# A delta-rule layer's three linears on two float32r terms, three products a step

### What is the reference?

```python
def gdn_project(h, w_in, conv_w, a_log, dt_bias):
    p = h @ w_in                                  # [512, 1024] @ [1024, 4128]
    qkv = jax.nn.silu(centred_depthwise_conv(p[..., :3 * GDN_WIDTH], conv_w))    # 5 taps
    z = p[..., 3 * GDN_WIDTH:4 * GDN_WIDTH]
...
def gdn_out(o, z, norm_g, w_out):
    o = rmsnorm(o, norm_g) * jax.nn.silu(z.reshape(b, l, h, dv))
    return o.reshape(b, l, h * dv) @ w_out        # [512, 1024] @ [1024, 1024]
```

### Which lines change?

A new helper makes two float32r terms of the activations: ScalarE copies, which rounds, and VectorE subtracts the copy from the original. A new linear makes the same two terms of each chunk of weights, in a ring of three, two chunks ahead of the chunk whose bank is being emptied, and multiplies high by high, low by high and high by low. The qkv, z and output linears use it. The raw projection of qkv has two buffers and not 24, and the new linear is unrolled where the old one is a loop.

```diff
--- before.py
+++ after.py
@@ -341,6 +341,106 @@
     psum_free.done(BANKS + chunks)
 
 
+def split_terms(k, src, kc, parts):
+
+    high = k.sig("tt_high")
+    with k.nc.Block() as block:
+        @block.scalar
+        def _(act):
+            for c in range(kc):
+                act.activation(parts[:, 0, c], src[:, c], ACT.Copy).then_inc(high.h, 1)
+
+        @block.vector
+        def _(dve):
+            for c in range(kc):
+                dve.wait_ge(high.h, high.at(c + 1))
+                dve.tensor_tensor(parts[:, 1, c], src[:, c], parts[:, 0, c].bitcast(F32), ALU.subtract)
+    high.done(kc)
+
+
+def linear_split(k, parts, kc, T, n, evac, stream, engine="scalar", after=None, beside=None):
+
+
+    nc = k.nc
+    made, psum_free = k.sig("lin_made"), k.sig("lin_psum_free")
+    high, split = k.sig("px_u_high"), k.sig("px_u_split")
+    groups, chunks = n // BANK, n // P
+    per = BANK // P
+    BANKS, RING, AHEAD = 4, 3, 2
+    wb, loaded = stream.wb, stream.loaded
+    with ExitStack() as ctx:
+        ws = k.sb(ctx, "w_terms", [RING, 2, kc, P], F32R)
+        ps = k.banks(ctx, BANKS)
+
+        def raw(ch):
+            return wb[:, ch // per % 2, :, ch % per * P:ch % per * P + P]
+
+        with nc.Block() as block:
+            @block.sync
+            def _(sp):
+                for g in range(2, groups):
+                    sp.wait_ge(split.h, split.at((g - 1) * per))
+                    stream.fetch(sp, g, g % 2)
+
+            @block.tensor
+            def _(pe):
+                for ch in range(chunks):
+                    pe.wait_ge(split.h, split.at(ch + 1))
+                    pe.wait_ge(psum_free.h, psum_free.at(ch + 1))
+                    r = ch % RING
+                    for c in range(kc):
+                        for w, x in ((0, 0), (0, 1), (1, 0)):
+                            m = pe.matmul(ps[:, ch % BANKS, 0:T], ws[:, r, w, c], parts[:, x, c], start=(c + w + x == 0), stop=(c == kc - 1 and w == 1))
+                    m.then_inc(made.h, 1)
+
+            def high_w(act, ch):
+                if ch < chunks:
+                    act.wait_ge(loaded[ch // per % 2].h, loaded[ch // per % 2].at(DMA_DONE * (ch // (2 * per) + 1)))
+                    if ch >= RING:
+                        act.wait_ge(made.h, made.at(ch - RING + 1))
+                    act.activation(ws[:, ch % RING, 0], raw(ch), ACT.Copy).then_inc(high.h, 1)
+
+            def low_w(dve, ch):
+                if ch < chunks:
+                    dve.wait_ge(high.h, high.at(ch + 1))
+                    dve.tensor_tensor(ws[:, ch % RING, 1], raw(ch), ws[:, ch % RING, 0].bitcast(F32), ALU.subtract).then_inc(split.h, 1)
+
+            def empty(eng, ch):
+                eng.wait_ge(made.h, made.at(ch + 1))
+                evac(eng, ps[:, ch % BANKS, 0:T], ch).then_inc(psum_free.h, 1)
+                if after:
+                    after(eng, ch)
+
+            @block.scalar
+            def _(act):
+                if engine == "scalar":
+                    act.sem_inc(psum_free.h, BANKS)
+                for ch in range(AHEAD):
+                    high_w(act, ch)
+                for ch in range(chunks):
+                    high_w(act, ch + AHEAD)
+                    if engine == "scalar":
+                        empty(act, ch)
+
+            @block.vector
+            def _(dve):
+                if engine == "vector":
+                    dve.sem_inc(psum_free.h, BANKS)
+                for ch in range(AHEAD):
+                    low_w(dve, ch)
+                for ch in range(chunks):
+                    low_w(dve, ch + AHEAD)
+                    if engine == "vector":
+                        empty(dve, ch)
+                    elif beside:
+                        beside(dve, ch, psum_free, psum_free.at(BANKS + 1) + ch)
+    loaded[0].done(DMA_DONE * -(-groups // 2))
+    loaded[1].done(DMA_DONE * (groups // 2))
+    for x in (made, high, split):
+        x.done(chunks)
+    psum_free.done(BANKS + chunks)
+
+
 def linear_tok(k, hT, kc, tiles, out, stream):
 
 
@@ -531,7 +631,7 @@
 
 
 
-def gdn_qkv(k, hT, params, qkvT, raw, stream):
+def gdn_qkv(k, parts, params, qkvT, raw, stream):
 
 
 
@@ -549,7 +649,7 @@
                 dve.sem_inc(freed.h, 1)
 
         def evac(eng, psum, ch):
-            return eng.activation(flat(raw[:, bass.ds(ch, 1), :, 2:SEQ + 2]), spans(psum), ACT.Copy)
+            return eng.activation(flat(raw[:, ch % 2:ch % 2 + 1, :, 2:SEQ + 2]), spans(psum), ACT.Copy)
 
         def convolve(dve, ch, made, value):
             dve.wait_ge(made.h, value)
@@ -557,7 +657,7 @@
             dve.wait_ge(freed.h, freed.at(1) + ch)
             for t in range(5):
                 tap = params[:, bass.ds(ch * 5 + (a0 + t), 1)]
-                src = flat(raw[:, bass.ds(ch, 1), :, t:t + SEQ])
+                src = flat(raw[:, ch % 2:ch % 2 + 1, :, t:t + SEQ])
                 if t == 0:
                     dve.tensor_scalar(acc[:], src, tap, None, ALU.mult).then_inc(tapped.h, 1)
                 else:
@@ -567,7 +667,7 @@
         def squash(eng, ch):
             eng.wait_ge(tapped.h, tapped.at(5) + ch * 5)
             eng.activation(spans(qkvT[:, bass.ds(ch, 1), :].rearrange("p a t -> p (a t)")), acc[:], ACT.Silu).then_inc(freed.h, 1)
-        linear_T(k, hT, DC, TALL, 3 * D, evac, stream=stream, after=squash, beside=convolve)
+        linear_split(k, parts, DC, TALL, 3 * D, evac, stream=stream, after=squash, beside=convolve)
     tapped.done(5 * 24)
     freed.done(24 + 1)
 
@@ -1113,8 +1213,10 @@
                 w_ab = Stream(k, c2, W["gdn_w_in"][:, 4 * D:4 * D + 32], DC, bufs=1)
                 w_qkv = Stream(k, c2, W["gdn_w_in"][:, 0:3 * D], DC)
                 modulated(k, 0, xT, TALL, hT, C("one"), params, mod, "norm1_g", 0, begin=(w_qkv, w_ab))
-                raw = k.sb(c2, "qkv_raw", [24, 2, SEQ + 4])
-                gdn_qkv(k, hT, params, qkvT, raw, w_qkv)
+                raw = k.sb(c2, "qkv_raw", [2, 2, SEQ + 4])
+                parts = k.sb(c2, "h_terms", [2, DC, TALL], F32R)
+                split_terms(k, hT, DC, parts)
+                gdn_qkv(k, parts, params, qkvT, raw, w_qkv)
                 linear_tok(k, hT, DC, 4, ab, w_ab)
             qT, kT, vT = qkvT[:, 0:8, :], qkvT[:, 8:16, :], qkvT[:, 16:24, :]
             normalise_heads(k, qkvT[:, 0:16], 16, TALL, consts, 1.0, lambda h: float(P) ** -0.5 if h < 8 else 1.0)
@@ -1145,17 +1247,19 @@
             zT = k.sb(ctx, "zT", [8, TALL])
             w_z = Stream(k, ctx, W["gdn_w_in"][:, 3 * D:4 * D], DC)
             w_out = Stream(k, ctx, W["gdn_w_out"], 8)
+            parts = k.sb(ctx, "h_terms", [2, DC, TALL], F32R)
             normalise_heads(k, oT, 8, TALL, consts, 1.0 / P, lambda h: PARAMS(params, "gdn_norm_g"), (w_z, w_out))
+            split_terms(k, hT, DC, parts)
 
             def evac_z(eng, psum, ch):
                 return eng.activation(zT[:, bass.ds(ch, 1), :].rearrange("p a t -> p (a t)"), psum, ACT.Silu)
 
             def times_z(dve, ch, made, value):
                 dve.wait_ge(made.h, value)
-                o = oT[:, bass.ds(ch, 1), :]
-                dve.tensor_tensor(o, o, zT[:, bass.ds(ch, 1), :], ALU.mult)
-            linear_T(k, hT, DC, TALL, D, evac_z, stream=w_z, beside=times_z)
-            residual_linear(k, oT, 8, TALL, xT, w_out, mod, 2)
+                dve.tensor_tensor(oT[:, ch], oT[:, ch], zT[:, ch], ALU.mult)
+            linear_split(k, parts, DC, TALL, D, evac_z, stream=w_z, beside=times_z)
+            split_terms(k, oT, 8, parts)
+            residual_linear(k, parts, 8, TALL, xT, w_out, mod, 2, split=True)
 
 
 def rms_heads(k, vT, heads, T, one, gain, width=P):
@@ -1195,7 +1299,7 @@
         s.done(heads)
 
 
-def residual_linear(k, hT, kc, T, xT, stream, mod=None, part=None, x0=0):
+def residual_linear(k, hT, kc, T, xT, stream, mod=None, part=None, x0=0, split=False):
 
     spans = [(0, 0, CTX), (1, CTX, TALL)] if T == TALL else [(1, 0, T)]
 
@@ -1208,7 +1312,7 @@
                 scalar = mod[:, bass.ds(ch + part * DC, 1), vec]
                 m = eng.scalar_tensor_tensor(out=dst, in0=psum[:, a:b], scalar=scalar, in1=dst, op0=ALU.mult, op1=ALU.add)
         return m
-    linear_T(k, hT, kc, T, D, evac, engine="vector", stream=stream)
+    (linear_split if split else linear_T)(k, hT, kc, T, D, evac, engine="vector", stream=stream)
 
 
 def modulated(k, layer, xT, T, out, one, params, mod, gain, part, x0=0, begin=()):
```

### What did one profiled run look like?

The page is one execution under the profiler, slowest core; times in us unless marked ns, Lnnn a source line. Parts: engine busy times, 40 slices in busy tenths (PEclk is TensorE's granted clock), DMA queues, the critical chain, the costliest instruction groups (busy, mean ns, idle before and its releaser), DMA issues. The chain is left out here.

```text
span 4816.8 us, 61078 instructions
## 1 busy us (share of the span) xinstructions
PE 3917.1 (81%) x20597; PEld 2741.0 (57%) x20597; DVE 2315.2 (48%) x5082; ACT 1610.5 (33%) x3031; POOL 170.6 (4%) x148
## 2 busy tenths in 40 slices
PE   5988998986749999999878568999728777777676
PEld 2447997443648888888755457999615422222222
DVE  0435664179956666666535877888253200000001
ACT  1224333022954444444324176666112211111111
POOL 0003332000000000000000000000000000000000
PEclk7978999998979999999989789999857888888878
DMA  7200001051464444444321149998222099999996
GB/s 278 70 0 1 1 1 71 15 212 62 140 196 175 174 174 174 174 174 174 118 100 44 36 124 349 318 317 286 83 105 90 25 408 427 427 428 428 427 427 281
DMA packets 302744, 904.96 MB, mean 188 GB/s; under 512 B 18672, under 2 KB 138736, under 8 KB 277104
## 3 DMA queue, kind: packets, MB, share of 16 engines
q1 hardware_dynamic: 302576, 902.68, 49.7%
HBM read 851.24 MB, written 51.38 MB: 187 GB/s over the span
## 5 line engine op out<-in xcount | busy, mean ns | idle before, releaser
L1685 PE MATMUL pd<-h_parts,u_parts 128*128 128x512 f32 x2048 | 485.3, 396 | 45.4 <-DVE u_parts L1771 45.4
L1698 PE MATMUL po<-act_parts,v_parts 128*128 128x512 f32 x2048 | 484.4, 394 | 10.1 <-DVE v_parts L1776 7.5
L1685 PEld LDWEIGHTS pd<-h_parts,u_parts 128*128 128x128 f32 x2048 | 385.6, 188 | 139.7 <-DVE u_parts L1771 45.6
L2808 PE MATMUL pb<-moe_ring,moe_xs 128*32 128x512 f32 x2048 | 335.2, 761 | 135.8 <-DMA moe_ring<-in_moe_gu 119.9
L1698 PEld LDWEIGHTS po<-act_parts,v_parts 128*128 128x128 f32 x2048 | 385.1, 189 | 104.8 <-DVE v_parts L1776 21.8
L2859 DVE TENSOR_TENSOR moe_hidden<-moe_silu,pg 128x512 f32<-128x512 f32 x16 | 11.0, 688 | 653.5 <-PE pg L2797 528.8
L1891 PE MATMUL pd<-h_parts,u_parts 128*128 128x256 f32 x2048 | 264.2, 283 | 43.4 <-DVE u_parts L1970 43.4
L296 PE MATMUL ps<-hT,w_stream 128*128 128x512 f32 (+1 forms) x672 | 269.4, 565 | 27.8 <-ACTq L316 27.8
L1891 PEld LDWEIGHTS pd<-h_parts,u_parts 128*128 128x128 f32 x2048 | 260.9, 191 | 53.5 <-DVE u_parts L1970 43.8
L1513 PE MATMUL ps<-first_ind,second_ind 128*128 128x128 f32 x1536 | 224.3, 298 | 77.6 <-DVE second_ind L1499 48.3
L1513 PEld LDWEIGHTS ps<-first_ind,second_ind 128*128 128x128 f32 x1536 | 197.5, 204 | 104.9 <-issue 67.4
(11 more groups left out here) (449 smaller groups left out, 6297.9 us busy)
## 6 DMA issues: line engine op xcount, KB each, us to landing
moe_ring<-in_moe_gu SPq DMA_DIRECT2D x128, 2048.0 KB, 26.7
u_stream<-in_peer_u SPq DMA_DIRECT2D x256, 512.0 KB, 6.3
v_stream<-in_peer_v SPq DMA_DIRECT2D x256, 512.0 KB, 5.4
moe_ring<-in_moe_down SPq DMA_DIRECT2D x64, 2048.0 KB, 26.2
ada_ring<-in_ada_w SPq DMA_DIRECT2D x24, 2048.0 KB, 17.9
peer_gates<-gate_stage SPq DMA_DIRECT2D x6, 8192.0 KB, 30.4
g_stream<-peer_gates SPq DMA_DIRECT2D x128, 256.0 KB, 5.0
w_stream<-in_gdn_w_in SPq DMA_DIRECT2D x8, 2048.0 KB, 8.2
```

Of the source, the lines that this page charges most:

```text
L1685: m = pe.matmul(pd[:, j, 0:T], us[:, j, w, c], h[:, w, c], start=(c + w == 0), stop=(c == DC - 1 and w == 1))
L1698: m = pe.matmul(po[:, (c + b) % 4, 0:T], vs[:, j, w, (c + b) * P:(c + b) * P + P], aparts[:, 4 * half + j, w], start=(j + w == 0), stop=(j ...
L2808: m = pe.matmul(pb[32 * q:32 * q + 32, n % 2, :], xs[:, u % 2, c], w[:, c, :], start=(c < 4), stop=(c >= 4))
```

### How long did it take before?

| what | value |
|---|---|
| median of three runs | 4819.22 us (4817.01 to 4820.24) |
| the profiled execution's own time | 4818.59 us |
| its span in the trace | 4816.8 us |
| mean granted TensorE clock | 0.891 |
| TensorE matmul busy | 3917.1 us (81%) |
| VectorE busy | 2315.2 us (48%) |
| ScalarE busy | 1610.5 us (33%) |
| qkv linear, first to last matmul | 116.11 to 284.04 us |
| output linear, first to last matmul | 900.08 to 955.25 us |

### What happened to the run time?

About level: a run takes 0.36% less time than it did.

The changed kernel takes 4799.00 us (median of five runs, 4796.91 to 4806.74) against 4819.41 us before; the ratio is 0.9964, with a 95% interval of 0.9952 to 0.9977. That is faster by 20 us, where 20 us slower was forecast. The profiled execution took 4799.0 us, its span is 4797.2 us, and the mean granted clock is 0.89, as before.

A forecast was written before the change was run, and what follows sets the result against it. The prediction took TensorE to bound the qkv linear before and a ScalarE-VectorE series after, with TensorE still bounding z and output. Adding about 20 us for qkv and 1 us for the others gave 4819 + 20 + 1 = 4840 us, range 4824 to 4854.

The forecast's parts named there:

- The turn of the qkv linear: qkv linear: convolution, squash, copy, subtraction and handovers in series take 7.35 us, against TensorE's 6.86 us a chunk before.
- the taps: qkv linear's convolution, from first tap to squash: 4.35 us, read before the change and kept in the new turn.
- the handovers: qkv linear, between the engines' instructions in one turn: about 0.1 us added to the series.
- 11 us more: qkv linear: cost of 23 turns at 7.35 instead of 6.86 us.
- The preparation: Ahead of each linear's first matmul: splitting activations and making first weight terms costs 9 to 10 us.
- the eight subtractions: Activation split ahead of each linear: eight subtractions of 0.69 us behind one copy of 0.60 us.
- The z and output linears: TensorE-bound: 10 us saved each, 9 to 10 us spent ahead of each; together 0 to 2 us slower.
- The clock: z and output linears: a cold clock after the longer gap may cost 2 us.
- The price of a product: TensorE: 0.232 us a float32r matmul, from the expert stage; 24 make 5.6 us a chunk.
- The way in which the forecast could fail: qkv linear: term work overlaps convolution, TensorE sets 5.6 us, kernel about 4800 us; faster by over 0.2% had chance 0.07.

### Why was the prediction wrong?

The main cause of the outcome: on two float32r terms a chunk's products take 5.44 us of TensorE's time and not 6.86 us, and this gain arrives because the other side of the qkv linear, a series over ScalarE and VectorE, takes 6.42 us a turn, less than the 6.86 us that TensorE needed before. The series is that short because the change also turned the convolution's addresses and waits into constants. Neither part does it alone. With the three linears unrolled and the products left in float32 the kernel took 4816.88 us, a ratio of 0.9999 to before. With the float32r products and a register instruction put back ahead of each tap it took 4814.81 us against 4819.64 us before on the same chip, and its qkv linear took 3 us longer than before the change. With both it takes 4799.00 us against 4819.41 us.

- **The turn of the qkv linear was put at 7.35 us, and this step failed.** The sum was 4.35 us of taps, 0.63 us of squash, 1.06 us of copy, 1.22 us of subtraction and 0.1 us of handovers. The members of the series and their order were right: squash, copy, subtraction, taps, 6.42 us a turn, with TensorE idle 0.69 us in each. The first wrong term was the taps. They take 3.66 us after the change. The 4.35 us held 0.18 us of idle time ahead of each of the four later taps and 0.13 us ahead of the squash, which the forecast carried over as if it were work, though the diff writes the linear without a loop. In each of these gaps the trace before shows a register instruction (0.093 us on VectorE, 0.052 us on ScalarE). After the change there is none, and the gaps are 0.036 and 0.03 us, while a tap takes 0.752 us as before. With register instructions put back ahead of the taps alone, and the two raw buffers kept, the taps took 4.10 us and the turn 6.85 us. The second wrong term was the handovers, by 0.25 us in the same direction: they were added as 0.1 us, but the next instruction of an engine starts up to 0.1 us before the record of the one before it ends, so the squash, the copy and the subtraction advance the series by 0.54, 1.08 and 1.14 us. The two last turns, which make no terms, took 4.82 us each. From the first squash to the last the stage takes 144.4 us where it took 154.8 us: 10 us less, and 11 us more had been forecast.

- **The sequencer's part.** The Trainium skill, in "Perfetto Trace Analysis", section "Sequencer Loop", says that a sequencer reads its instructions in turn, puts engine instructions into a queue and works off control instructions itself. The trace agrees as far as it reaches: with two instructions of the sequencer ahead of each, four taps take 3.44 us, without them 3.12 us.

- **The preparation was put at 9 to 10 us ahead of each linear, which was mis-sized.** The idle time ahead of the products grew by 7.8 us in the qkv linear (from 1.2 to 9.0 us) and by 8.0 us in each of the others; the eight subtractions, summed as 5.5 us, take 4.9 us. The qkv linear also got part of it back, which the sum left out: its first bank is emptied 7.9 us after the first matmul (121.80 to 129.70) and not 11.4 us after it (116.12 to 127.53, a table load of 1.28 us in it). Counted from the last modulated activation, its first squash starts only 1.5 us later than before (21.2 us against 19.7 us).

- **The z and output linears were put at 0 to 2 us slower together, and they are 5.2 us faster.** TensorE still sets them, as forecast. Their products are shorter by 11.5 and 9.7 us, about the 10 us forecast, and the preparation takes 8.0 us of that in each. The clock cost about what was feared: over these two stages the granted clock is 0.93 and 0.95, after about 9 us in which TensorE ran nothing, and it was 0.97 and 1.00 before. The z linear had already begun at granted clock 0.50 (1.2 GHz) before the change, from 840.5 to 845.5 us, and its products gained the full 8 x 1.42 = 11.4 us. The output linear had begun at 1.00, and now it also begins at 0.50: 1.7 us of its gain went there.

- **The price of a product was nearly right.** 0.232 us a float32r matmul was taken from the expert stage. Here one follows another at 0.227 us, 5.44 us a chunk where 5.6 us had been put. A float32 matmul of the same size took 0.858 us (two records of 0.429 us), 3.8 times as much. The Trainium skill, in "FP8 and Floating Point Precision", section "TensorE Precision Notes", puts true float32 at four passes through the array, which agrees with that ratio.

- **The way in which the forecast could fail had named 4800 us, but for another reason.** It let TensorE set the qkv linear, with 10 us of preparation. TensorE doesn't set it, so that the measured time lies by that number is chance. When the copy was moved beside the taps and the subtraction behind them, with the terms made three chunks ahead, TensorE did set it: the turn fell to 5.44 us and the kernel took 4783.35 us.

- **What the linears don't account for.** The three of them give 14.0 us of the 19.6 us between the profiled spans. The other 5.6 us lie in untouched stages and were not traced to a cause; runs of one kernel differ by more than that.

### What carries over to other kernels?

When a faster product hands the lead to another engine, that engine's cycle has to be summed as the new code runs it: idle time between dependent instructions that held register instructions went here when the loop was unrolled (0.18 us ahead of a tap became 0.04 us), and it doesn't show as a gain until something needs the time. Constants in place of registers were worth nothing while TensorE led (4816.88 us against 4817.6 us before on the same chip) and about 15 us once it didn't (4814.81 against 4799.00 us). And a wait in the middle of an engine's turn, here ScalarE's for the convolution, is a place to put other work ahead of: the copy moved there, with the subtraction moved behind the taps, brought another 16 us.

### What did the runs show of the hardware that was not expected?

Four dependent taps on VectorE, each with a wait on the one before, follow one another at 0.79 us where one is 0.75 us long, so 0.04 us lie between them as long as no register instruction does. The Trainium skill, in "VectorE: DVE Perf Modes", section "The DRAIN you can't avoid", says that a semaphore after each operation added nothing to a row of eight copies. No run here has the taps without their waits. With register instructions for the taps' weights and waits the step was 0.90 us, and 0.93 us in the kernel before, where a register instruction of 0.093 us stood in the gap and not one of 0.057 us. TensorE's granted clock stayed at 1.00 in the qkv linear although it idled 0.69 us in each turn of 6.42 us.
